# Sparse attention on one core: products of head pairs in the compressed branch, and the softmax scale applied inside the transpose

### What is the reference?

```
s      = einsum(q, kc)                     # compressed branch: 31 block keys per group
p_cmp  = where(vis, softmax(where(vis, s, NEG)), 0)
o_cmp  = p_cmp @ vc
s      = einsum(q, selected keys);  p_slc = softmax(masked s);  o_slc = p_slc @ values
s      = einsum(q, window keys);    p_win = softmax(masked s);  o_win = p_win @ values
o      = gate0 * o_cmp + gate1 * o_slc + gate2 * o_win
out    = o @ w_out
```

### Which lines change?

1. In the compressed branch the keys of a group are laid out once as a block-diagonal pair (`kpair`: head c of a pair on its 64 partitions, in its own 32 columns, zeros elsewhere), the values likewise (`vpair`, the second copy moved to partitions 32 to 62 by a DMA on SyncE). One product then gives the scores of two heads; two transposes instead of four bring them back, into the other half of bank 7; one product instead of two adds the compressed values; the copy on ScalarE has 62 partitions x 256 instead of 31 x 512. `c_first` goes.
2. In the main branches VectorE no longer scales E. It writes a diagonal 128x128 matrix per head, identity times reciprocal times gate, and TensorE multiplies each block of E with it as an ordinary product in place of the transpose. The multiplication of reciprocal and gate as an instruction of its own goes.
3. E is now read by TensorE, so `maxima` waits, from unit 4 on, until the products of the unit four before are done.
4. `table` gets seven more instructions on VectorE, and the first scores and values wait for the tables.

```diff
-    W = [p2[:, 20 + 2 * u:22 + 2 * u, :] for u in range(R)]
+    diag = [p2[:, 20 + u, 0:2 * P].rearrange("p (c q) -> p c q", c=2) for u in range(R)]
...
-    ce = [m.W[:, u * 4 * NCMP:(u + 1) * 4 * NCMP].rearrange("p (c n) -> p c n", c=4) for u in range(2)]
+    C = NCMP + 1
+    ce = [m.W[:, u * 4 * C:(u + 1) * 4 * C].rearrange("p (c n) -> p c n", c=4) for u in range(2)]
+    vpair = m.GB[0:2 * C, S:2 * S].rearrange("p (g x) -> p g x", g=NG)
+    kpair = m.GB[:, 2 * S:2 * S + 2 * C * NG].rearrange("p (g c n) -> p g c n", g=NG, c=2)
...
                 if u == 0:
-                    dve.wait_ge(masked, 2)
+                    dve.wait_ge(masked, 9)
+                if u >= R:
+                    dve.wait_ge(transposed, u - R + 1)
...
                 step(dve.reciprocal(x[:, 6:8], x[:, 4:6]))
-                step(dve.tensor_tensor(x[:, 6:8], x[:, 6:8], gates[:, t, h0:h0 + 2, 1 + j], ALU.mult))
                 if u >= R:
                     dve.wait_ge(transposed, u - R + 1)
                 for c in range(2):
-                    out = dve.tensor_scalar(W[u % R][:, c, 0:nk], E[u % R][:, c, 0:nk], x[:, 6 + c:7 + c], None, ALU.mult)
+                    out = dve.tensor_scalar(diag[u % R][:, c, :], m.ident[:, :], x[:, 6 + c:7 + c],
+                                            gates[:, t, h0 + c:h0 + c + 1, 1 + j], ALU.mult, ALU.mult)
...
-                        out = pe.transpose(ps[:, 4 + i // 4, (i % 4) * P:(i % 4 + 1) * P], W[u % R][:, c, b * P:(b + 1) * P],
-                                           m.ident[:, :])
+                        out = pe.matmul(ps[:, 4 + i // 4, (i % 4) * P:(i % 4 + 1) * P], E[u % R][:, c, b * P:(b + 1) * P],
+                                        diag[u % R][:, c, :], start=True, stop=True, skip_group_check=True)
...
+                if u == 0:
+                    pe.wait_ge(v_paired, 16)
+                    pe.wait_ge(masked, 9)
                 if j == 0:
-                    for c in range(2):
-                        h = 2 * rp + c
-                        pe.matmul(o[c], m.vc[0:NCMP, g * 64:(g + 1) * 64], WTc[0:NCMP, (4 * g + turn[t]) % 8, h * P:(h + 1) * P],
-                                  start=True, stop=False, skip_group_check=True)
+                    pe.matmul(ps[:, 6, 0:P], vpair[:, g, :], WTc[0:2 * C, (4 * g + turn[t]) % 8, rp * P:(rp + 1) * P],
+                              start=True, stop=False, skip_group_check=True)
...
-                for c in range(2):
-                    r = slice(64 * c, 64 * c + 64)
-                    if c:
-                        pe.wait_ge(c_first, i + 1)
-                    for h in (c, c + 2):
-                        out = pe.matmul(ps[:, 7, h * NCMP:(h + 1) * NCMP], p2[r, 2 * g + h // 2, t * P:(t + 1) * P],
-                                        m.kc[r, g * NCMP:(g + 1) * NCMP], start=True, stop=True, skip_group_check=True)
-                    if c == 0:
-                        out.then_inc(c_first, 1)
+                if i == 0:
+                    pe.wait_ge(masked, 7)
+                for rp in range(2):
+                    out = pe.matmul(ps[:, 7, 2 * rp * C:2 * (rp + 1) * C], p2[:, 2 * g + rp, t * P:(t + 1) * P],
+                                    kpair[:, g].rearrange("p c n -> p (c n)"), start=True, stop=True, skip_group_check=True)
...
-                for h in range(4):
-                    out = pe.transpose(ps[0:NCMP, 7, h * P:(h + 1) * P], ce[i % 2][:, h, :], m.ident[:, :])
+                for rp in range(2):
+                    out = pe.transpose(ps[0:2 * C, 7, 2 * P + rp * P:2 * P + (rp + 1) * P],
+                                       ce[i % 2][:, 2 * rp:2 * rp + 2, :].rearrange("p c n -> p (c n)"), m.ident[:, :])
...
-                act.activation(WTc[0:NCMP, i % 8, :], ps[0:NCMP, 7, :], ACT.Copy).then_inc(c_copied, 1)
+                act.activation(WTc[0:2 * C, i % 8, 0:2 * P], ps[0:2 * C, 7, 2 * P:4 * P], ACT.Copy).then_inc(c_copied, 1)
 
         def table(dve):
             yield -20.0
+            dve.memset(kpair, 0.0).then_inc(masked, 1)
+            dve.memset(ce[0], 0.0).then_inc(masked, 1)
+            dve.memset(ce[1], 0.0).then_inc(masked, 1)
             dve.memset(mask[:, 0:S - P], 0.0).then_inc(masked, 1)
             dve.tensor_copy(mask[:, S - P:S], m.tri).then_inc(masked, 1)
+            dve.wait_ge(masked, 3)
+            for c in range(2):
+                r = slice(64 * c, 64 * c + 64)
+                dve.tensor_copy(kpair[r, :, c, 0:NCMP], m.kc[r, :].rearrange("p (g n) -> p g n", g=NG)).then_inc(masked, 1)
+            dve.memset(vpair, 0.0).then_inc(masked, 1)
+            dve.wait_ge(masked, 8)
+            dve.tensor_copy(vpair[0:NCMP, :, 0:64], m.vc[0:NCMP, :].rearrange("p (g x) -> p g x", g=NG)).then_inc(masked, 1)
+
+        def values_in(sp):
+            sp.wait_ge(masked, 8)
+            sp.dma_start(vpair[C:C + NCMP, :, 64:2 * 64], m.vc[0:NCMP, :].rearrange("p (g x) -> p g x", g=NG)).then_inc(v_paired, 16)
+            sp.wait_ge(v_paired, 16)
```

More of the change, by code:

```diff
@@ L2616, in sparse_window @@
     names = ("msk", "sc", "st", "exp", "wa", "tr", "cp", "pv", "hi", "lo",
-             "cs", "cst", "cpre", "cexp", "cw", "ctr", "ccp", "cf", "mx", "od")
+             "cs", "cst", "cpre", "cexp", "cw", "ctr", "ccp", "vp", "mx", "od")
     with stage(nc, *(f"sp_{x}" for x in names)) as (
             block, masked, scored, steps, exp_done, weighted, transposed, copied, valued, hi, lo,
-            c_scored, c_steps, c_pre, c_exp, c_weighted, c_transposed, c_copied, c_first, maxed, out_done):
+            c_scored, c_steps, c_pre, c_exp, c_weighted, c_transposed, c_copied, v_paired, maxed, out_done):
         stats = lambda u: sm[:, 8 * (u % R):8 * (u % R) + 8]
@@ L2758, in cmp_dve @@
                 g, t = i // 4, order[i % 4]
-                e, x = ce[i % 2], cs[i % 2]
+                e, x = ce[i % 2][:, :, 0:NCMP], cs[i % 2]
                 yield cmp_at(i) + 0.8
@@ L2765, in cmp_dve @@
                 vis = m.cmpvis[:, t * NCMP:(t + 1) * NCMP][:, None, :].to_broadcast([P, 4, NCMP])
-                step(dve.tensor_tensor(e, ps[:, 7, 0:4 * NCMP].rearrange("p (c n) -> p c n", c=4), mask, ALU.add))
+                step(dve.tensor_tensor(e, ps[:, 7, 0:4 * C].rearrange("p (c n) -> p c n", c=4)[:, :, 0:NCMP], mask, ALU.add))
                 step(dve.tensor_reduce(x[:, 0:4], e, AX.X, ALU.max))
@@ L2780, in cmp_act @@
                 act.wait_ge(c_pre, i + 1)
-                act.activation(ce[i % 2], ce[i % 2], ACT.Exp, scale=SCALE64).then_inc(c_exp, 1)
+                e = ce[i % 2][:, :, 0:NCMP]
+                act.activation(e, e, ACT.Exp, scale=SCALE64).then_inc(c_exp, 1)
                 yield cmp_at(i) + 6.8
@@ L2785, in cmp_act, with _ @@
                     act.wait_ge(valued, 16 * (i // 4 - 2) + 8 + 2 * (i % 4) + 1)
-                act.activation(WTc[0:NCMP, i % 8, :], ps[0:NCMP, 7, :], ACT.Copy).then_inc(c_copied, 1)
+                act.activation(WTc[0:2 * C, i % 8, 0:2 * P], ps[0:2 * C, 7, 2 * P:4 * P], ACT.Copy).then_inc(c_copied, 1)
         def table(dve):
             yield -20.0
+            dve.memset(kpair, 0.0).then_inc(masked, 1)
+            dve.memset(ce[0], 0.0).then_inc(masked, 1)
+            dve.memset(ce[1], 0.0).then_inc(masked, 1)
             dve.memset(mask[:, 0:S - P], 0.0).then_inc(masked, 1)
             dve.tensor_copy(mask[:, S - P:S], m.tri).then_inc(masked, 1)
+            dve.wait_ge(masked, 3)
[9 more added lines that the diff above has]
+            sp.wait_ge(v_paired, 16)
+        @block.sync
+        def _(sp):
+            values_in(sp)
         @block.tensor
```

### What did one profiled run look like?

The page is one execution under the profiler, slowest core; times in us unless marked ns, Lnnn a source line. Parts: engine busy times, 40 slices in busy tenths (PEclk is TensorE's granted clock), DMA queues, the critical chain, the costliest instruction groups (busy, mean ns, idle before and its releaser), DMA issues. The chain is left out here.

```text
span 3329.4 us, 48516 instructions
## 1 busy us (share of the span) xinstructions
PE 3171.2 (95%) x19852; PEld 1902.6 (57%) x19852; DVE 1858.9 (56%) x3271; ACT 1305.7 (39%) x2351; POOL 82.8 (2%) x148
## 2 busy tenths in 40 slices
PE   7999989999999999999999998999999899999998
PEld 3576756756666556745756455454445556664444
DVE  5248667565644555767577466663333548863334
ACT  3234444434432324444454344343322226743322
POOL 0000001100000000001000000000000000000000
PEclk8999999999999999999999999999999999999999
DMA  7411111121122221111221332222223320023222
GB/s 302 152 52 39 39 43 39 36 90 39 39 93 84 88 73 65 39 56 48 65 80 61 116 125 76 76 89 101 101 86 104 122 79 1 2 80 111 101 91 87
DMA packets 48908, 264.17 MB, mean 79 GB/s; under 512 B 6024, under 2 KB 9736, under 8 KB 28080
## 3 DMA queue, kind: packets, MB, share of 16 engines
q1 hardware_dynamic: 48512, 260.94, 22.5%
q10 hardware_dynamic: 176, 0.13, 0.0%
HBM read 254.66 MB, written 4.19 MB: 78 GB/s over the span
## 5 line engine op out<-in xcount | busy, mean ns | idle before, releaser
L313 PE MATMUL banks<-h_sb,wsplit_sb 128*128 128x512 f16 (+2 forms) x8256 | 1581.1, 348 | 47.1 <-PEq L86 13.8
L313 PEld LDWEIGHTS banks<-h_sb,wsplit_sb 128*128 128x128 f16 x8256 | 800.2, 98 | 789.4 <-issue 117.6
L298 DVE SCALAR_TENSOR_TENSOR wsplit_sb<-ring_sb,wsplit_sb 128x1024 f16<-128x1024 f32 (+2 forms) x428 | 471.1, 1115 | 434.2 <-ACT wsplit_sb L288 431.7
L288 ACT ACTIVATE wsplit_sb<-ring_sb 128x1024 f16<-128x1024 f32 (+2 forms) x428 | 405.0, 962 | 622.6 <-PE banks L313 605.0
L313 PE MATMUL banks<-quads,wsplit_sb 128*128 128x512 f16 (+2 forms) x3300 | 590.4, 337 | 4.4 <-PEq L86 4.4
L313 PEld LDWEIGHTS banks<-quads,wsplit_sb 128*128 128x128 f16 x3300 | 321.9, 98 | 255.5 <-issue 11.6
L313 PE MATMUL banks<-wsplit_sb,h_sb 128*128 128x256 f16 x2112 | 240.3, 274 | 0.0
L313 PEld LDWEIGHTS banks<-wsplit_sb,h_sb 128*128 128x128 f16 x2112 | 207.2, 98 | 31.4 <-issue 6.0
L532 ACT ACTIVATE quads<-banks 128x256 f32<-128x256 f32 (+2 forms) x214 | 98.7, 464 | 304.1 <-PE banks L313 303.7
L619 PE MATMUL banks<-quads 64*128 64x256 f32 (+3 forms) x432 | 110.9, 500 | 19.7 <-DVE W_sb L1428 12.6
L1652 ACT ACTIVATE work_sb<-banks 128x768 f32<-128x768 f32 (+1 forms) x80 | 58.0, 725 | 173.6 <-PE banks L1663 133.0
(11 more groups left out here) (336 smaller groups left out, 3169.0 us busy)
## 6 DMA issues: line engine op xcount, KB each, us to landing
ring_sb<-in_w_in SPq DMA_DIRECT2D x52, 1024.0 KB, 4.8
ring_sb<-in_w_ffn SPq DMA_DIRECT2D x44, 1024.0 KB, 4.8
ring_sb<-in_w_merge SPq DMA_DIRECT2D x48, 768.0 KB, 4.4
ring_sb<-in_w_ffn SPq DMA_DIRECT2D x32, 704.0 KB, 4.0
quads<-in_w_mod SPq DMA_DIRECT2D x12, 1024.0 KB, 23.4
x_sb<-in_w_mod SPq DMA_DIRECT2D x12, 1024.0 KB, 7.5
ring_sb<-in_w_ab SPq DMA_DIRECT2D x12, 1024.0 KB, 5.0
ring_sb<-in_w_nsa SPq DMA_DIRECT2D x10, 1024.0 KB, 5.0
```

The source lines that it names most:

```text
L288: act.activation(m.wsplit[:, s, 0, half * n:half * n + n], m.ring[:, s, half * n:half * n + n], ACT.Copy, scale=WSCALE).then_inc(w.hi[s], 1)
L298: dve.scalar_tensor_tensor(m.wsplit[:, s, 1, half * n:half * n + n], m.ring[:, s, half * n:half * n + n], WSCALE, m.wsplit[:, s, 0, half * ...
L313: mm = pe.matmul(p.bank, *p.terms(k, pw, px), start=(p.opens and k == 0 and z == 0), stop=(p.closes and k == p.depth - 1 and z == 2))
```

### How fast was the old version?

| | |
|---|---|
| three runs | 3326.47 us median (3321.55 to 3327.25) |
| profiled execution | 3331.19 us, its span 3329.4 us |
| stage `sparse_window` | about 2730 to 2927 us of the span |
| mean granted TensorE clock | 0.982 of full speed |

### Faster or slower?

The edit hardly moved the run time (+0.49%).

| | before | after |
|---|---|---|
| median of the runs compared | 3326.86 us (4 runs) | 3340.64 us (4 runs, 3339.99 to 3342.03) |
| profiled execution's span | 3329.4 us | 3338.9 us |
| stage, from VectorE's first memset to the next stage's first L313 | 197.3 us | 210.5 us |
| mean granted clock | 0.982 | 0.985 |

The change is slower by half a per cent: ratio 1.0049, 95% interval 1.0038 to 1.0061, +13.8 us between the medians. The forecast was 3340.5 us. The two profiled executions differ by 9.4 us only, because the one of the kernel before came to the stage 3.8 us later (2730.36 against 2726.60 us); in twelve profiles this start lies between 2718.9 and 2730.4 us, and what follows the stage takes 403.5 us in each, so the stage is where the kernels differ.

What follows compares the result with a forecast made beforehand. TensorE, with least slack, was taken to bound the stage: +10.1 us if all its idle time goes, +3.1 for idle time kept, +1.0 for the prologue, so +14 us: 3340.5 us, own range 3334 to 3348, wider range 3320 to 3355.

Steps and rivals of the forecast that it cites:

- the prologue: Stage's start: VectorE issues nine instructions instead of two ahead of its first compressed step; +1.0 us (bounds 0 and 2).
- The products: Main branches on TensorE: a product costs 0.114 us more than a transpose; +4.56 us per eight units, +36.5 for all 320.
- (a): Rival, main branches: a product is cheaper than at L642, down to a transpose's price; 3307.5 us, chance 12%.
- (d): Rival, main branches: a product costs four transposes, +106 us before savings and idle time; about 3404 us, chance 2%.
- The compressed branch on TensorE: Scores save 0.62 us and transposes back 0.16 per step, values nothing; -1.56 us per eight units.
- The idle time: TensorE idles 2.01 us per eight units with compressed steps, 2.35 without; most absorbs added work, 0.4 us stays.
- rival (c): TensorE's idle time stays, as the chain transposes, copy, next transposes grows by the longer burst; +27 us, 3354 us, chance 15%.
- VectorE's relief: VectorE sheds 3.0 us of 21.99 per eight units; TensorE is ahead in load, so only waits are removed.
- The sign given for VectorE's waits: If the forecast is right, VectorE waits for TensorE for 4 us or more in a stretch of eight units.
- The new wait, the DMA: Maxima wait for unit u-4, but scores come later anyway; the DMA's first reader comes some 19 us later: zero each.
- The half-clock start: Stage's start to 2761 us, prices doubled: about 20 products add 4.6 us, three compressed steps save 4.7; zero.
- Rival (b): Nearly even: all idle time goes, a drain is spared per step, full clock comes sooner (4 us likely); 3331.5 us, chance 24%.

Runs made afterwards that it cites:

- e4_fold: Kernel before with the new compressed branch; main branches scale E by reciprocal and gate in one VectorE instruction, then transpose as before; 3312.42 us, ratio 0.9957.
- e1_pairs: Kernel after with the main branches of the kernel before, so only the compressed branch is changed; 3313.34 us, ratio 0.9968 to the kernel before.
- e5_ring6: Kernel after with six buffers for E instead of four, so maxima wait for the unit six before; 3338.29 us, ratio 1.004 to the kernel before.
- e7_copyfirst: e4_fold with ScalarE's copies planned at u + 3.2 instead of u + 3.3; 3301.85 us, ratio 0.9934 to the kernel before.

### Why the prediction came out as it did

The total was right, 3340.64 against 3340.5 us, and so was its mechanism: TensorE gets more work than its idle time can take. That it was met within 0.2 us is luck: two terms were off in opposite directions. On the stage as divided above the forecast said +2.1 for the opening (the prologue and 0.78 of a stretch), +7.0 for five stretches, +4.8 for the last two; measured were -3.2, +9.1 and +7.3, so the opening was put 5.3 us too high and the rest 4.6 too low.

- **The products: right.** +4.56 us per eight units were forecast, 9.43/2 = 4.7 measured where there are steps. The price read off L642, 0.224 us, holds here (0.223). The rival of a cheaper product (a) needed under 0.18. The one of four times a transpose (d) falls too: the Trainium skill, "TensorE: Matmul & The Clock Gate", section "Terms", has the transpose mode four times as fast for FP32; the loads here give 0.223/0.110 = 2.0.
- **The compressed branch on TensorE: right.** -1.56 forecast, 3.27/2 = -1.6 measured; scores 0.59 us for 0.62.
- **The idle time: mis-sized.** All but 0.4 us of 2.01 was to go, 1.6 per stretch; 2.39/2 = 1.2 went. Half of the miss is the sample: the stretch opened in the earlier trace rows has 2.01 us idle, its neighbour 1.56. The other half is what stays: 1.18/2 = 0.6, where 0.4 was kept. In the last group 1.05 us stay, and TensorE's busy time rises by 22.36 - 17.27 = 5.1 us instead of 4.56, so that a stretch grows by 3.8 us instead of 2.6. The lengths named as signs, 23 to 23.5 us and near 22, were passed: 24.3 and 23.4. ScalarE's list did not hide it all, as rival (c) had feared; (c) in full, 3354 us, did not come.
- **VectorE's relief buys only waits: right, its size wrong.** `e4_fold` shows the first, at no gain in the total over `e1_pairs`. Of 3.0 us per stretch, 1.4 + (44.3 - 38.7)/8 = 2.1 came by its instructions, 1.5 by its busy time from `e1_pairs` to after: the second scalar's price was taken as "nothing or some 50 ns", and the sum went by nothing; it is 57, in 16 instructions per stretch.
- **The sign given for VectorE's waits was wrong.** It was to wait for TensorE for 4 us; in the stretch shown it waits 1.2 us at the maxima and 0.8 at the compressed steps, and 4.9 us for ScalarE's exponentials, while ScalarE stands at its copies for 5.8. The neighbour has 1.3, 1.7, 2.0 and 6.8. Most of the wait for TensorE's bursts is on ScalarE.
- **The new wait, the DMA: zero, right** (`e5_ring6` for the wait; the DMA was issued at 2728.69 us, and the first reader of its values started at 2747.63). **The prologue:** +1.1 for +1.0.
- **"The half-clock start ... Zero": the step that failed.** The work was doubled at a half-clock time held fixed. In the profiles with pairs the clock is back 3 to 10 us sooner. From `before` to `e1_pairs` (20 us) the opening falls by 7.6 us, and to `e4_fold` (27 us) by 4.7, where 4.7 less the prologue's 1.0 were forecast; the products then add 4.4 (`e1_pairs` to after), as forecast (4.6). Rival (b) had this, at 4 us, but also all idle time gone, and that did not come with it.

### What carries over to other kernels?

A saving on an engine with slack does not pay for work on the engine without: folding the scale into the transpose took 1.5 to 2 us per stretch from VectorE and doubled the price of each block on TensorE. Price such a trade by the busy time and the idle time of the tightest engine, over a full period of the schedule (here two stretches, not one), and charge what exceeds the idle time in full. When several lighter versions end at the same length, look for an instruction that is ready but stands behind others in a list: here one planned time, 3.3 to 3.2, was worth some 7 us in the stretches of the kernel with pairs and folded scale (10.6 us between the medians).

### What did the runs show that was not expected?

- The granted clock came back for good 30 to 31 us after the stage's start in the four profiles without pairs and after about 20 or 27 us in the eight with them; the cause is open. The times of the kernel before go with the mean granted clock: of 17 runs the shortest, 3318.62 us, had 0.987, the longest, 3331.11 us, 0.982.
- A VectorE instruction with two per-partition scalars is dearer than one with a single scalar, 345 against 288 ns at 128 columns; at 512 columns, in `e7_copyfirst`, 556 against 487:

```profile
L2668 DVE TENSOR_SCALAR quads<-work_sb,small_sb,quads 128x512 f32<-128x512 f32 x28 | 14.4, 556 | 0.5
```
